# Sparse attention heads two in flight, and a plain first unit of the mixing output product

## The edit

The scores of head h+2 are made between the turn and the output of head h, not those of h+1 ahead of that turn; they wait for the copies of the turned probabilities of head h, not for a head's finished output. The outputs of heads go to a bank of the product ring, which is free there, so a score bank is free once the turned probabilities are copied. Four pieces of the memory product run ahead of the first turn, and later one a head and one more every fourth head. ScalarE takes the exponentials of h+1 ahead of the copies of h. VectorE takes the maxima of two heads first, and those of h+2 after the scaling of h. Unit 0 of out2 becomes plain; the weight sums of the other seven all come after the heads.

```diff
-ORDER = [("branch_b0", 0) if unit == ("branch_b", 0) else ("branch_b", unit[1] - 1) if unit[0] == "branch_b" else unit
-         for unit in ORDER]
+for _name in ("branch_b", "out2"):
+    ORDER = [(_name + "0", 0) if unit == (_name, 0) else (_name, unit[1] - 1) if unit[0] == _name else unit
+             for unit in ORDER]
...
+        n_out = psg[(UNIT_AT["mem_v", 1][1] + 1) % 4]
...
-                if h in (4, 10):
-                    pool.wait_ge(sem("compress_steps"), 2)
-                    sum_weights(pool, "out2", h // 10, 0, o2_sums_of(h // 10))
...
                 if h >= 2:
-                    pe.wait_ge(sem("attn_head_done"), NSA_AT_HEAD + h - 1)
+                    pe.wait_ge(sem("attn_pt"), NSA_SOFT_AT + h - 1)
...
                 if h == 0:
                     pe.wait_ge(sem("nsa_values_in"), 32)
-                out = nsa_banks(h)[0][r, 0:256]
+                    pe.wait_ge(bank_free[UNIT_AT["nv", 1][1] % 4], UNIT_AT["nv", 1][1] // 4 + 1)
+                else:
+                    pe.wait_ge(sem("attn_head_done"), NSA_AT_HEAD + h)
+                out = n_out[r, 0:256]
...
             scores(0)
+            scores(1)
+            pe.wait_ge(sem("mem_loaded"), 32)
+            for _ in range(4):
+                next(memory)
             for h in range(NH):
-                if h + 1 < NH:
-                    scores(h + 1)
                 turn(h)
-                if h == 0:
-                    pe.wait_ge(sem("mem_loaded"), 32)
                 next(memory, None)
+                if h + 2 < NH:
+                    scores(h + 2)
                 output(h)
-                if h % 2 == 0:
+                if h % 4 == 0:
                     next(memory, None)
...
+                if h + 1 < NH:
+                    exponentials(h + 1)
                 act.wait_ge(sem("attn_turned"), NSA_SOFT_AT + h + 1)
...
                 act.drain().then_inc(sem("attn_pt"), 1)
-                if h + 1 < NH:
-                    exponentials(h + 1)
                 act.wait_ge(sem("attn_out"), NSA_AT_HEAD + h + 1)
-                act.activation(hT[r, 8 + b, :], bank[0][r, 0:256], ACT.Copy).then_inc(sem("attn_head_done"), 1)
-                if h in (5, 11):
+                act.activation(hT[r, 8 + b, :], n_out[r, 0:256], ACT.Copy).then_inc(sem("attn_head_done"), 1)
+                if h in (4, 10):
                     store_unit(act, *LATE[3 + h // 6])
...
-            for h in range(NH):
+            def maxima(h):
...
+            maxima(0)
+            maxima(1)
+            for h in range(NH):
...
                 dve.wait_ge(sem("attn_exp"), NSA_SOFT_AT + h + 1)
...
                     .then_inc(sem("attn_probs"), 1)
+                if h + 2 < NH:
+                    maxima(h + 2)
...
         def out2_pool(pool):
-            for u in range(2, 8):
-                group_used(pool, "out2", u - 2, 0)
+            pool.wait_ge(sem("attn_head_done"), NSA_AT_HEAD + NH)
+            for u in range(7):
+                if u >= 2:
+                    group_used(pool, "out2", u - 2, 0)
                 sum_weights(pool, "out2", u, 0, o2_sums_of(u))
-                if u == 2:
+                if u == 1:
                     xa_pool(pool)
 
         def out2_pe(pe):
+            pe.wait_ge(sem("attn_head_done"), NSA_AT_HEAD + NH)
+            run(unit_quarters(pe, "out20", 0, hT))
             short_pe(pe, "out2", hT, o2_sums_of, o2_combined, "attn_head_done", NSA_AT_HEAD + NH,
-                     unit_sums(pe, "out2", yT, "ln_mean"))
+                     unit_sums(pe, "out2", yT, "ln_mean", 1))
...
         def out2_dve(dve):
             dve.wait_ge(sem("attn_head_done"), NSA_AT_HEAD + NH)
-            combine_source_dve(dve, "out2", source_blocks(hT), o2_combined)
-            for u in range(8):
-                two = slice(2 * u, 2 * u + 2)
-                recombine_dve(dve, "out2", u, o2_first[u % 2], *o2_temps, yT[:, 2 * u, :], yT[:, 2 * u + 1, :])
+            combine_source_dve(dve, "out2", source_blocks(hT), o2_combined, ("out20", 0))
+            b = UNIT_AT["out20", 0][1] % 4
+            dve.scalar_tensor_tensor(yT[:, 0:2, :], xT[:, 0:2, :], ALPHA, psg[b][:, :].rearrange("p (h t) -> p h t", h=2),
+                                     ALU.mult, ALU.add).then_inc(bank_free[b], 1)
+            dve.drain().then_inc(sem("ln_units"), 1)
+            for u in range(7):
+                two = slice(2 * u + 2, 2 * u + 4)
+                recombine_dve(dve, "out2", u, o2_first[u % 2], *o2_temps, yT[:, 2 * u + 2, :], yT[:, 2 * u + 3, :])
...
```

More of the change, by code:

```diff
@@ L69 @@
 ORDER += [(s[0], u) for s in STAGES if s[0] not in ("rkv", "lora", "qk", "v") for u in range(s[1])]
-ORDER = [("branch_b0", 0) if unit == ("branch_b", 0) else ("branch_b", unit[1] - 1) if unit[0] == "branch_b" else unit
-         for unit in ORDER]
+for _name in ("branch_b", "out2"):
+    ORDER = [(_name + "0", 0) if unit == (_name, 0) else (_name, unit[1] - 1) if unit[0] == _name else unit
+             for unit in ORDER]
 LATE = [("ng", 0), ("nv", 0), ("nv", 1), ("mem_k", 1), ("mem_v", 0), ("mem_v", 1)]
 ORDER = [unit for unit in ORDER if unit not in LATE]
-_first = ORDER.index(("out2", 0))
+_first = ORDER.index(("out20", 0) if ("out20", 0) in ORDER else ("out2", 0))
 ORDER[_first:_first] = LATE
@@ L92, in plan @@
     shape = {s[0]: s for s in STAGES}
-    shape["branch_b0"], shape["branch_b"] = ("branch_b0", 1, 1, 16, "T"), ("branch_b", 7, 1, 16, "T")
-    home["branch_b0"], home["branch_b"] = home["branch_b"], home["branch_b"] + 1
+    for name in ("branch_b", "out2"):
+        shape[name + "0"], shape[name] = (name + "0", 1, 1, 16, "T"), (name, 7, 1, 16, "T")
+        home[name + "0"], home[name] = home[name], home[name] + 1
     out, at, loads, ready, bank, store = {}, {}, [], [], 0, 0
@@ L743, in squares_pe, with unit_sums @@
             mm.then_inc(sem("norm_sum"), 1)
-        def unit_sums(pe, name, src, done):
+        def unit_sums(pe, name, src, done, first=0):
             st = PLAN[name]
@@ L763, in after @@
             def after(u):
-                released = u // per_slot * per_slot
+                released = first + u // per_slot * per_slot
                 for v in range(max(0, released - per_slot), released) if u % per_slot == 0 else ():
@@ L767, in after @@
                 if u == st.units - 1:
-                    for v in range(released, st.units):
+                    for v in range(released, first + st.units):
                         last = add(v)
@@ L2339, in nsa_dve @@
                 dve.tensor_scalar(n_st[:, 8:14], n_st[:, 0:6], -HSCALE, None, ALU.mult).then_inc(sem("attn_max"), 1)
+            maxima(0)
+            maxima(1)
+            for h in range(NH):
+                n_s, n_pt, n_cs, n_ct, n_st = nsa_bufs[h % 2]
+                cs = n_cs.rearrange("p (q n) -> p q n", q=2)[:, :, 0:NCMP]
                 dve.wait_ge(sem("attn_exp"), NSA_SOFT_AT + h + 1)
```

## What the kernel has to compute

```python
def nsa_mixer(q, k_cmp, v_cmp, k_slc, v_slc, k_swa, v_swa, gates, cmp_pos, cmp_w1, cmp_w2, rel_bias):
    ...
        s_c = jnp.einsum('bqgrd,bngd->bgrqn', qb, kc).astype(jnp.float32) * scale + head_bias(dist_c)
        p_c = masked_softmax(s_c, dist_c >= 0)
        o_c = jnp.einsum('bgrqn,bngd->bqgrd', p_c.astype(vc.dtype), vc)
    ...
        p_s = masked_softmax(s_s, (dist_s >= 0)[:, :, None])
        o_s = jnp.einsum('bgrqm,bgqmd->bqgrd', p_s.astype(vs.dtype), vs)
    ...
        p_w = masked_softmax(s_w, mask_w)
        o_w = jnp.einsum('bgrqk,bkgd->bqgrd', p_w.astype(vwb.dtype), vwb)
        gb = lax.dynamic_slice_in_dim(gates, q0, Q_BLOCK, axis=1).reshape(bsz, Q_BLOCK, n_g, n_r, 3)
        o = gb[..., 0:1] * o_c + gb[..., 1:2] * o_s + gb[..., 2:3] * o_w
    ...
def hybrid_mixer(...):
    ...
    return jnp.concatenate([y_s5, y_sb, y_nsa], axis=-1) @ w_out

def second_block(...):
    ...
        h = layer_norm(ALPHA * h + mix, ln_g[l, 0], ln_b[l, 0])
        xa = memory_cross_attention(h, mem, xa_wq[l], xa_wkv[l], xa_wo[l])   # k, v = split(mem @ wkv)
```

## The kernel as it stood

| what | value |
| --- | --- |
| median of 3 executions | 4004.12 us (4003.25 to 4006.57) |
| the profiled execution, and its span | 4000.66 us, 3998.9 us |
| mean granted TensorE clock | 0.984 |
| busy share of TensorE, VectorE, ScalarE, GpSimd | 96%, 44%, 15%, 31% |
| stretch 2756 to 2900 us: TensorE, VectorE, ScalarE, GpSimd busy | 125.23, 74.80, 60.40, 32.57 us |
| its granted clock | 0.92 |
| granted clock 2747 to 2757, 2757 to 2766, 2775 to 2785, 2833 to 2838 us | 0.78, 0.68, 0.57, 0.65 |
| waits of TensorE (weight loads) in 2756 to 2900 us for the scaled probabilities (line 2351) | 17.2 us in 4, the longest 7.3 |
| waits of TensorE (weight loads) there for the copy of a head's output (line 2292) | 8.3 us in 7 |

### One profiled run, no edit

One profiled execution on the slowest core, in us unless ns is written; L12 is line 12 of the kernel. 1 busy time (PEld: TensorE's weight loads), 2 busy tenths in 40 slices (PEclk: granted clock), 3 DMA queues, 4 the chain that ended last, 5 costly groups with the idle time before them and its releaser, 6 DMA issues.

```text
span 3998.9 us, 65082 instructions
## 1 busy us (share of the span) xinstructions
PE 3850.0 (96%) x28244; PEld 3556.8 (89%) x28244; DVE 1755.2 (44%) x3078; ACT 600.0 (15%) x1315; POOL 1242.1 (31%) x783
## 2 busy tenths in 40 slices
PE   8999999999999998999999999998998899999997
PEld 7888888888787998999999998777697899999997
DVE  1344425650222613111135446642522688888544
ACT  0333311110111011000000010222402211111001
POOL 0000000003321864777750000001150577775000
PEclk9999999999999998999999999998999999999999
DMA  6566654447654443444445454436242344444542
GB/s 236 201 227 227 221 197 177 166 175 222 201 180 169 157 148 110 169 168 169 169 160 174 157 205 168 156 128 165 69 177 86 110 169 169 169 168 164 174 155 79
DMA packets 109117, 668.80 MB, mean 167 GB/s; under 512 B 23056, under 2 KB 27472, under 8 KB 78496
## 3 DMA queue, kind: packets, MB, share of 16 engines
q1 hardware_dynamic: 64208, 549.01, 38.1%
q0 software_dynamic: 21088, 69.73, 6.0%
q10 hardware_dynamic: 23536, 45.92, 3.2%
HBM read 611.34 MB, written 53.25 MB: 166 GB/s over the span
## 4 chain that ended last, share of the span: by engine, by line
PE 89%; DVE 3%; issue 2%; ACT 2%; POOL 1%; POOLq 1%; DVEq 1%; ACTq 0%; DMA 0%
PE product_bank L550 46%; PE product_bank L598 31%; PE product_bank L392 3%; PE mixer_bank L742 1%; PE mixer_bank L758 1%; POOL arena L519 1%; POOLq L521 1%; POOLq L518 0%; POOL arena L522 0%; ACT xT L859 0%; PE mixer_bank L1271 0%; PE mixer_bank L1285 0%; PE mixer_bank L1122 0%; DVE arena L1357 0%; DVE arena L2350 0%
## 5 line engine op out<-in xcount | busy, mean ns | idle before, releaser
L598 PE MATMUL product_bank<-hT,weight_ring 128*128 128x256 f32 x3648 | 810.9, 380 | 0.0
L598 PEld LDWEIGHTS product_bank<-hT,weight_ring 128*128 128x128 f32 x3648 | 688.5, 190 | 102.8 <-issue 10.2
L550 PE MATMUL product_bank<-hT,weight_ring 128*128 128x128 f32 x3680 | 457.6, 277 | 12.7 <-DVEq L1628 5.8
L550 PEld LDWEIGHTS product_bank<-hT,weight_ring 128*128 128x128 f32 x3680 | 435.8, 193 | 15.3 <-DVEq L1628 6.0
L550 PE MATMUL product_bank<-arena,weight_ring 128*128 128x128 f32 x3200 | 398.5, 275 | 0.0
L550 PEld LDWEIGHTS product_bank<-arena,weight_ring 128*128 128x128 f32 x3200 | 378.5, 192 | 0.6
L517 POOL TENSOR_TENSOR arena<-weight_ring 128x1024 f32<-128x1024 f32 x89 | 212.2, 2385 | 469.8 <-PE product_bank L550 300.7
L574 DVE TENSOR_TENSOR arena<-product_bank,arena 128x128 f32<-128x128 f32 x127 | 36.9, 290 | 730.2 <-PE product_bank L550 730.2
L2592 DVE SCALAR_TENSOR_TENSOR arena<-arena 128x256 f32<-128x256 f32 x176 | 321.4, 1864 | 15.3 <-ACT arena L2557 11.9
L520 POOL TENSOR_TENSOR weight_ring<-weight_ring 128x1024 f32<-128x1024 f32 x111 | 272.6, 2456 | 0.0
L550 PE MATMUL product_bank<-hT,arena 128*128 128x128 f32 x2048 | 251.1, 277 | 0.1
(11 more groups left out here) (493 smaller groups left out, 5322.2 us busy)
## 6 DMA issues: line engine op xcount, KB each, us to landing
weight_ring<-in_weights SPq DMA_DIRECT2D x213, 2048.0 KB, 8.0
weight_ring<-in_weights SPq DMA_DIRECT2D x128, 512.0 KB, 5.6
weight_ring<-in_weights SPq DMA_DIRECT2D x64, 384.0 KB, 5.7
units<-out_stage ACTq DMA_DIRECT2D x87, 256.0 KB, 7.9
rwkv_keep<-arena ACTq DMA_DIRECT2D x16, 1282.0 KB, 6.2
arena<-rwkv_keep POOLq DMA_DIRECT2D x8, 1280.0 KB, 7.8
arena<-units POOLq DMA_DIRECT2D x36, 256.0 KB, 3.3
arena<-units POOLq DMA_DIRECT2D x48, 128.0 KB, 6.0
```

The source lines that it names most:

```text
L550: mm = pe.matmul(bank[:, at * P:at * P + P], lhs[:, j, :], rhs[:, j, :], start=g == 0 and n in (0, 3) and j == 0, stop=g == n_groups - 1 a ...
L598: mm = pe.matmul(psg[b][:, half * T:half * T + T], lhs, rhs, start=k == 0, stop=k == 15)
```

## Forecast, written ahead of the run

A new ring among the engines was to bound the heads: fourteen rounds of 9.25 us plus about 10, some 140 instead of 142.4 us; with at most 2.0 us more in the product, near zero: 4005 us, range 3997 to 4019.

## Measured

The kernel needs nearly the same time, 0.28% more.

The kernel after the change takes 4017.7 us, the median of 8 executions (4016.17 to 4019.74), against 4005.6 us before: a ratio of 1.0028, 95% interval 1.0017 to 1.0039. It is slower by 12.1 us by the medians, 11.2 us by the ratio.

What follows compares the result with a forecast made beforehand.

Steps and rivals of the forecast that it cites:

- the first gap: TensorE's idle 7.21 us ahead of the first head's turn, low clock after; four memory-product pieces fill it, turn no earlier.
- The ring: In the heads: scaling 1.87, turn and copies 2.75, scores and maxima 4.52; with handovers about 9.25 us a head, fourteen rounds 129.5.
- The clock: TensorE's granted clock in the heads: rounds summed at full clock; its fall was named only as a way to loss.
- The last head and its tail: End of the heads, behind fourteen rounds: about 10 us, added to 129.5 for some 140 in place of 142.4.
- strongest way to a loss: In the heads: TensorE idles some 2 us a round, its clock falls, 14 rounds stretch by 2 us: about 4032 us.
- The relief from the weight sums: In the heads: VectorE's operations no longer run beside GpSimd's weight sums, which move behind the heads; no size given.
- The product: Mixing product behind the heads: at most 2.0 us more, and VectorE's combination of the source perhaps held up a microsecond.
- the plain unit: First unit of the mixing product: eight products' columns for seven, one more group, at most 2.0 us.
- the first sums: Start of the mixing product: GpSimd's weight sums, moved behind the heads, have the whole plain unit to run beside.
- the chances: Whole kernel: faster 0.17, same 0.53, slower 0.30.

## Review

### Why the prediction was right in its range, and what in it was mis-sized

The main cause of the slowdown is the order of two heads in flight. With scores, exponentials and maxima put back to one head in flight, and all else of the change kept, the head stretch took 115.1 us in place of 149.6 and the kernel 3981.8 us in place of 4017.7. The rest of the change is a gain in the heads and a loss behind them:

| kernel | heads, us | mixing product, us | whole, us |
| --- | --- | --- | --- |
| before | 142.4 | 112.8 | 4005.6 |
| the change | 149.6 | 121.2 | 4017.7 |
| old heads, weight sums behind them, first unit plain | 126.0 | 122.7 | 3992.6 |
| the change with one head in flight | 115.1 | 121.0 | 3981.8 |
| the change with GpSimd's four loads later | 149.6 | 115.1 | 4011.7 |

In the heads, from 142.4 us: -16.3 for the weight sums taken from beside them, -10.9 for the outputs in the product bank and the four pieces in the first gap, which were not told apart (126.0 to 115.1), +34.4 for the order. In the product +8.4.

Point by point:

- **The ring was right, and so was its length at full clock.** The prediction added up scaling, turn and copies, scores and maxima to 9.25 us a head; seven of the first fourteen rounds took 9.10 or 9.11. VectorE's maxima of head h+2 ahead of the scaling of h+1 are one link of it: with that order alone put back the heads took 134.8 us, 14.8 less. The other 19.7 us, down to 115.1, belong to what stayed of the new order: in that run TensorE waited 12.8 us for ScalarE's copies, which stand behind the next head's exponentials there, and its clock was 0.91 in place of 1.00. The filled first gap was right too: no wait is left ahead of the first turn, and the first round ran at 1.00, where it had run at 0.77 before.
- **The clock was the mis-sized term of the heads.** The sum took every round at full clock, about 140 us in all. Six of fourteen rounds ran at a granted clock of 0.84 each and took 10.7 to 10.8 us: 64.6 us in place of 54.6, and the stretch came out at 149.6. The last head and its tail took 11.8 us where the sum had about 10, with the last turn's round at 0.74. The prediction had named such a fall of the clock as its strongest way to a loss, with 2 us in all fourteen rounds; it was 1.65 in six. It tied the fall to idle times of 2 us. With the piece of the memory product moved behind the output no idle was longer than 1.4 us, and the clock was lower, 0.84 over the stretch. The low level is 1.2 GHz, the high one 2.4; what idle pattern brings the fall was not settled. The Trainium skill, page "TensorE: Matmul & The Clock Gate", section "HAM oscillation — how this bites in real kernels", tells of a kernel whose clock falls anew in every tile behind a wait. The rounds here agree in part: all six slow ones came behind a wait of 2.4 us, but three rounds behind the same wait held 1.00, and with the piece moved the clock fell without a wait over 1.4 us.
- **The relief from the weight sums was named, not priced, and it was large.** The old heads went from 142.4 to 126.0 us without the sums beside them, though they kept the 7.2 us gap ahead of their first turn. Put back beside the new heads the sums cost 14.4 us, and the turns behind them waited 6.66 and 7.63 us for VectorE. The prediction set the ring's 140 us against a "before" that held this loss, so heads that would have been 27 us faster without the new order looked like no change.
- **The product was the other mis-sized term.** The prediction gave it at most 2.0 us for the plain unit and held that the first sums would run within that unit. The plain unit's own products took 14.05 us against 12.6 for a unit of seven products, so its price was right. But the first sum took 15.4 us (2908.92 to 2924.35), with a pause of 4.90 us in it, and TensorE waited 1.51 us; and within the third sum GpSimd paused 7.10 us behind its own four loads, TensorE waited 4.38 us and then ran its next group in 3.50 us in place of 2.02. With the four loads two sums later the product took 115.1 us: 6.1 of its 8.4 us came from that place of the loads, a term that the prediction left out, although the trace of before shows a pause of 4.71 us behind the same loads.
- **The outcome and the chances.** The prediction gave 4005 us, 3997 to 4019, and no change as the likeliest; the time is 4017.7, slower by 0.28% (0.17% to 0.39%). The two things that its sum left out, ten microseconds of lower clock and six of GpSimd's pause, are what moved it from the middle to the edge: in the profiled executions the two stretches together lost 15.6 us where the sum had about none. That the time still lies in the range is owed to the width of the range, not to the sum.

### What to carry to other kernels

More work in flight made the heads longer here, because VectorE and ScalarE had to serve the newest head ahead of the oldest: write down the ring of each engine's order, as here scaling, turn, copies, scores, maxima, and compare its sum (9.1 us) with the work of the engine that is to be kept busy (6.7 us of TensorE in the same round). Price each part of a change that bundles several against the stretch without the others, since here a gain of 27 us in the heads hid a loss of 34. And before work of GpSimd is moved onto a path, look at what it issued just ahead of it.

### What the runs showed of the hardware that was not expected

VectorE's scalings can be held up for as long as GpSimd's sums run. The four scalings of a head in the kernel before, once beside the sums and, in the next head, without them (timelines):

```profile
2775.38 2.35 POOL L519 TENSOR_TENSOR arena<-arena,weight_ring 128x1024 f32<-128x1024 f32 x1 [2.94 <-issue]
2775.57 7.14 DVE L2350 TENSOR_SCALAR arena<-arena 128x128 f32<-128x128 f32 x4
...
2789.22 1.01 DVE L2350 TENSOR_SCALAR arena<-arena 128x128 f32<-128x128 f32 x4
```

The four took 7.14 us, as long as the three sums that ran meanwhile, against 1.01 alone. The Trainium skill, page "SBUF — State Buffer", section "Who interferes with whom", says that VectorE's `tensor_scalar` can run in a mode with two ports, in which it and a GpSimd instruction shut each other out for a whole instruction. The trace agrees in the times, 7.14 against 1.01 us; no row shows the mode.

GpSimd's sum behind its own four loads stood still until about their landing. In the kernel after the change the loads were issued from 2936.67, and the sum went on at 2948.30, 0.7 to 0.8 us behind the last packet of GpSimd's queue. In the kernel before and in four variants the pause was anything from 0.50 to 7.22 us, and in each the sum went on 0.5 to 0.9 us behind that last packet. The pause of 0.50 us is that of the loads issued two sums later, most of whose packets came before the next weights; there a load took 3.4 us to land (median), after the change 8.9.

The granted clock can fall with no idle time over 1.4 us (0.84 over the 158 us of heads with the piece of the memory product behind the output), and can hold at 1.00 with idle times of 0.65 us every second head (old heads without sums, behind the first round).
